# Forget-gate sums and the first head pair's score maxima, moved into the convolution part of the input projection

## The chip, the cores and the metric

The kernel runs on one core of one Trainium2 chip. The metric is the device time of one execution in microseconds; of the kernel before there are three timed runs and one more that was profiled.

## What is computed

Two layers of an encoder trunk for 1024 prompt rows and 64 sample rows that share their weights, width 1024, all in 32-bit floats. The part that the change touches is the mixer of the first layer:

```
z = x @ w_in                                   # 3 x 512 conv columns, q, k, v (512 each), 8 forget columns
y_A = a_b * conv3(a_c * a_x)                   # short causal convolution, 512 channels
logf = log_sigmoid(fl + b_f)                   # 8 heads
cum  = cumsum(logf over rows)                  # sample: over 2048 cached rows and 64 new ones
s    = q.k / 8 + cum[query] - cum[key]         # causal; softmax over keys; 8 heads of 64
o    = softmax(s) @ v
y    = concat(y_A, o) @ w_out
```

The SwiGLU mixers, the embedding gates and the whole second layer (RWKV-7) come after it and are not changed.

## The kernel before

Activations lie feature-major: a tile is 128 features by T = 1092 columns (1024 prompt, 64 sample, 4 of padding). A product with 1024 inputs is a *unit*: `split_unit` (line 425) multiplies in three rounded parts, 8 x 3 x 3 = 72 matmuls of 364 columns, into one of two sets of three PSUM banks (0 to 2 and 3 to 5). Unit n+2 waits until the readers of unit n have released its set (`read0`, `read1`). The weights of a unit come by a DMA of SyncE, and VectorE splits them ahead of the unit with `split_chunk` (line 1468: a cast and a subtraction, `wl_ready`). Every engine's program is written out by hand in order; semaphores join them. There is no planner.

The input projection runs as: 9 units for v; 8 units for q and k, copied to `B` by ScalarE; one unit with 8 rows for the forget gate (`wf`), to which VectorE adds the bias (line 1544, written to `B[0:8, 15]`); then 12 units of the convolution part, 3 for each of 4 channel tiles `c` (a_x, a_c, a_b). Their readers: ScalarE copies a_x (L1059); VectorE multiplies a_c by it (L1556), makes the three taps (L1565, L1436), and multiplies by a_b (L1571). VectorE also issues the weight splits between them: after a_x's copy, after a_c's product and after a_b's product. GpSimd stores two small pieces of each `c`, which VectorE waits for before it writes `TM[:, 1]` again.

Then comes what the change moves:

- ScalarE takes abs, exp and ln of the forget rows (L1067 to L1071). VectorE makes log f (L1436), fills a zero tile, copies the sample part (L1587), runs the cumulative sums as two scans (L1589, 1024 long, and L1590, 2112 long) and scales both by -8 (L1591, L1592); 8 partitions each. GpSimd had loaded the cached log f for it (L2024), once all units of the projection were done.
- TensorE keeps itself busy with `full_clock(16)` (16 products of 512 columns whose result nobody reads) and then runs `turn_sums` (line 533): 25 small products that turn the sums of 25 blocks of 128 rows into columns, in bank 2. ScalarE copies them to `CKT` (L1077).
- GpSimd writes both sums to DRAM, waits, and broadcasts the rows of each head back to 128 partitions as `BIAS`, one pair of heads at a time (L2042); then it loads the cache of a sample pair and prepares `QN` and `SEL`.
- `scores(0, j)` for j = 0 to 11 (line 541; L550, and L554 for the causal mask) writes q.k of pair 0 for one block of 128 queries and up to 512 keys to banks 0 and 1. `reduced(0, j)` on VectorE (line 1595, L1605) takes the running maximum of scores + `BIAS` into `TOP`, once for each of the two heads. Each side waits for the other: `scores(0, j)` waits for `s_read` of piece j-1. The pieces have, in order, 128, 256, 384, 512, 512, 128, 512, 256, 512, 384, 512 and 512 keys; j = 4, 6, 8 and 10 have no mask.
- `spread(0, 0)` after piece 3 and `spread(0, 1)` after piece 11 (line 578, L587, 16 matmul records each) spread the maxima of four query blocks over partitions into banks 0 and 1; ScalarE copies them to `MB` (L1086).
- `turned(0, 0)` (line 595, L605) is the first product of the attention loop proper. In that loop the scores of pair p + 1 run among the turned scores, exponentials and value products of pair p.

In these views L443 is the matmul of `split_unit` and L531 that of `full_clock`; L1436 is a helper of VectorE (`stt`) that many steps share.

Of the kernel before, what the change touches and what calls it, by code (L numbers as in the profile page):

```python
# [28 lines left out]
P = 128  # L29
# [110 lines left out]
def build_trunk(nc, I, O, stop=99):  # L140
    ctx = ExitStack()
    with ctx:
        def sb(name, shape, dt=F32):
            return ctx.enter_context(nc.sbuf_tensor(name, shape, dt))
# [18 lines left out]
        sb("DW", [P, 2, DOWN[0] * P])  # L163
# [42 lines left out]
        BIAS = [Af[:, SEQ * h:SEQ * h + SEQ] for h in range(HF)]  # L206
        TOP = [[Af[:, HF * SEQ + 16 * b + 8 * h:HF * SEQ + 16 * b + 8 * h + 8] for h in range(2)] for b in range(2)]
# [3 lines left out]
        CKT = Tf[:, 3200:3200 + 8 * (8 + NBLK)].rearrange("p (k h) -> p k h", h=HF)  # L211
        zcol = Tf[:, 3500:3501]
# [3 lines left out]
        o_ = 16 * T + 9 * 512  # L216
        RTOT, DUMP, SEL = (Bf[:, o_ + 512 * j:o_ + 512 * j + 512] for j in range(3))
        DUMP = [DUMP, Tf[:, 3600:3600 + 512]]
        SEL = SEL[0:HF].rearrange("p (a n) -> p a n", a=NA)
# [61 lines left out]
        def k(name):  # L281
            o, n = CST[name]
            return cst[:, o:o + n]
# [7 lines left out]
        def pset(s):  # L291
# [18 lines left out]
                 "cum_ready", "cum_out", "cum_in", "ckt_done", "ckt_ready", "mb_done", "mb_read", "x_add", "x_ready", "v_done", "r_log", "r_ready", "qn_ready", "sel_ready", "cumk_in", "kv_in2", "kv_in3", "turn_done", "stage_in", "staged", "s_done", "s_read", "p_ready", "e_ready",  # L310
# [86 lines left out]
        def _(pe):  # L397
# [125 lines left out]
            for j in range(3 * NA):  # L523
                split_unit(xh, xl)


# [6 lines left out]
            def turn_sums():  # L533
                pe.wait_ge(S["cum_ready"], 1)
                for blk in range(8 + NBLK):
                    n = P if blk < 8 + NBLK - 1 else C
                    cum = Tf[0:HF, NALL + P * blk:NALL + P * blk + n] if blk < 8 else Tf[0:HF, P * (blk - 8):P * (blk - 8) + n]
                    ins = nc.tensor.matmul(ps[0:n, 2, HF * blk:HF * blk + HF], cum, k("ident")[0:HF, 0:HF], start=True, stop=True)
                ins.then_inc(S["ckt_done"], 1)

            def scores(p, j):

                qb, n0, n = ROWS[j]
                if pieces(p, j):
                    pe.wait_ge(S["s_read"], pieces(p, j))
                if halves(p, int(j >= FIRST_HALF[0])):
                    pe.wait_ge(S["mb_read"], halves(p, int(j >= FIRST_HALF[0])))
                q, diag = P0 + P * qb, n0 + n == P * (qb + 1)
                for h, r in enumerate(HEAD):
                    ins = nc.tensor.matmul(ps[:, h, 0:n], B[r, p, q:q + P], B[r, NA + p, P0 + n0:P0 + n0 + n],  # L550
                                           start=True, stop=not diag, skip_group_check=True)
                if diag:
                    for h in range(2):
                        ins = nc.tensor.matmul(ps[:, h, n - P:n], identb[:, :], causb[:, 0:P],  # L554
                                               start=False, stop=True, skip_group_check=True)
                ins.then_inc(S["s_done"], 1)
# [439 lines left out]
        def _(act):  # L996
# [56 lines left out]
            t.skip(1)  # L1053
# [10 lines left out]
            z, e = B[0:HF, 15, :], Af[0:HF, 0:T]  # L1064
            act.wait_ge(S["dve_p"], t.up("dve_p"))
            act.wait_ge(S["mm_done"], t.val("mm_done"))
            nc.scalar.activation(e, z, ACT.Abs).then_inc(S["act_step"], 1)  # L1067
            act.wait_ge(S["act_step"], t.up("act_step"))
            nc.scalar.activation(e, e, ACT.Exp, scale=-1.0).then_inc(S["act_step"], 1)
            act.wait_ge(S["act_step"], t.up("act_step"))  # L1070
            nc.scalar.activation(e, e, ACT.Ln, bias=1.0).then_inc(S["act_p"], 1)  # L1071
            t.up("act_p")


            def turned_sums():
                act.wait_ge(S["ckt_done"], 1)
                nc.scalar.activation(CKT.rearrange("p k h -> p (k h)"), ps[:, 2, 0:HF * (8 + NBLK)],  # L1077
                                     ACT.Copy).then_inc(S["ckt_ready"], 1)
# [36 lines left out]
            turned_sums()  # L1115
# [311 lines left out]
        def _(dve):  # L1427
# [119 lines left out]

            for c in range(NA):
# [19 lines left out]
                step(nc.vector.memset(TM[:, 2, 0:PAD], 0.0))  # L1568
                s, mm, rd = t.unit()
# [5 lines left out]

            z, e = B[0:HF, 15, :], Af[0:HF, 0:T]
            nc.vector.memset(B[:, 12:16, 0:PAD], 0.0)
            nc.vector.memset(B[:, 12:16, S0 - PAD:S0], 0.0).then_inc(S["dve_p"], 1)
            t.up("dve_p")
            dve.wait_ge(S["act_p"], t.up("act_p"))  # L1580
            lf, zero = Af[0:HF, T:2 * T], Af[0:HF, 2 * T:2 * T + NALL]
            full, cum = Af[0:HF, 5000:5000 + NALL], Tf[0:HF, 0:NALL]
            cump = Tf[0:HF, NALL:NALL + SEQ]
            step(stt(lf, z, 0.0, e, ALU.min, ALU.subtract))
            step(nc.vector.memset(zero, 0.0))
            dve.wait_ge(S["cum_in"], t.up("cum_in", 16))
            step(nc.vector.tensor_copy(full[:, PAST:NALL], lf[:, S0:T]))  # L1587

            nc.vector.tensor_tensor_scan(cump, lf[:, P0:P0 + SEQ], zero[:, 0:SEQ], 0.0, ALU.add, ALU.subtract)  # L1589
            step(nc.vector.tensor_tensor_scan(cum, full, zero, 0.0, ALU.add, ALU.subtract))  # L1590
            step(nc.vector.tensor_scalar(cump, cump, -8.0, None, ALU.mult))  # L1591
            nc.vector.tensor_scalar(cum, cum, -8.0, None, ALU.mult).then_inc(S["cum_ready"], 1)  # L1592


            def reduced(p, j):

                qb, n0, n = ROWS[j]
                if j == 0:
                    dve.wait_ge(S["bias_in0"], 32 * (p + 1))
                dve.wait_ge(S["s_done"], pieces(p, j) + 1)  # L1600
                if pieces(p, j):
                    dve.wait_ge(S["s_read"], pieces(p, j))
                for h in range(2):
                    top = TOP[p % 2][h][:, qb:qb + 1]
                    ins = nc.vector.tensor_tensor_reduce(out=DUMP[h][:, 0:n], in0=ps[:, h, 0:n], in1=BIAS[2 * p + h][:, n0:n0 + n],  # L1605
                                                         scale=1.0, scalar=top if n0 else -3e38, op0=ALU.add, op1=ALU.max,
                                                         accum_out=top)
                ins.then_inc(S["s_read"], 1)
# [45 lines left out]
            for j in range(len(ROWS)):  # L1654
                reduced(0, j)
            nc.vector.memset(zcol, 0.0)
# [338 lines left out]
        def _(pool):  # L1995
# [13 lines left out]
            n_v = t.n["out_done"]  # L2009
            t.skip(8)  # L2010
# [3 lines left out]
            t.skip(1)  # L2014
            for c in range(NA):
# [8 lines left out]
            pool.dma_start(Af[0:HF, 5000:5000 + PAST], I["clogf"]).then_inc(S["cum_in"], 16)  # L2024
            pool.wait_ge(S["cum_ready"], 1)
            store(O["logf"], Af[0:HF, T:2 * T])
            pool.dma_start(d_cum, Tf[0:HF, NALL:NALL + SEQ]).then_inc(S["cum_out"], 16)
            pool.dma_start(d_cums, Tf[0:HF, 0:NALL]).then_inc(S["cum_out"], 16)
            pool.wait_ge(S["cum_out"], 32)
            pool.wait_ge(S["out_done"], t.val("out_done"))  # L2030

            d_c = d_cum.rearrange("(a h) n -> a h n", h=2)

# [4 lines left out]
            for i in range(NA):  # L2038
                if i:
                    pool.wait_ge(S["bias_in0"], 32 * i)  # L2040
                for h in range(2):
                    pool.dma_start(BIAS[2 * i + h], d_c[i:i + 1, h, :].to_broadcast([P, SEQ])).then_inc(S["bias_in0"], 16)  # L2042
# [311 lines left out]
```

## Time and profile before

| | |
|---|---|
| median of three runs | 4127.3 us (4125.62 to 4127.95) |
| profiled execution | 4123.89 us |
| its span | 4122.3 us |
| TensorE busy | 3726.8 us, 90% of the span |
| VectorE busy | 1461.3 us, 35% |
| ScalarE busy | 831.4 us, 20% |
| GpSimd busy | 203.2 us, 5% |
| mean granted clock of TensorE | 0.951 of full |

The span is the time from the first to the last instruction of the profile; the execution's own time is 1.6 us longer. The granted clock 1.00 is 2.4 GHz, and 0.50 is 1.2 GHz. An idle time in brackets at the end of a timeline row says what the engine waited for last.

### The profile page before, as it was taken

To read this page: it belongs to the slowest core of one execution; us is meant where nothing else is said; L and a number is where in the kernel's file an instruction comes from. 1 tells how busy PE (TensorE), PEld (TensorE's weight loads), DVE (VectorE), ACT (ScalarE), POOL (GpSimd) and SP (SyncE) were. 2 spreads that over 40 slices of the span, in tenths; PEclk is the share of its full clock that TensorE was granted. 3 is DMA by queue.
4 is the path that set the end of the run, shared out by engine and by line. 5 is a ranking of instruction groups with operands and counts; after the bars stand their busy time and mean duration, and the time that the engine had idled before them with its cause. 6 is when DMAs were issued, how large, how long until landed. Compare 5 with 4: busy or idle time off the path is not lost.

```text
span 4122.3 us, 64833 instructions
## 1 busy us (share of the span) xinstructions
PE 3726.8 (90%) x27922; PEld 3201.6 (78%) x27922; DVE 1461.3 (35%) x1951; ACT 831.4 (20%) x1107; POOL 203.2 (5%) x345
## 2 busy tenths in 40 slices
PE   7998899899999998878998868889797999999977
PEld 4996337789999998754564537878496999999967
DVE  3123544342212223432211645555635222222352
ACT  2000232210000001223311423333322000000021
POOL 0001000000000000000000211111100000000000
PEclk9998999999999999986999989999999999999989
DMA  2212002111121131002222652211311112112211
GB/s 87 73 53 85 21 21 76 70 45 41 46 83 48 46 124 47 29 21 107 96 74 103 258 187 54 53 45 52 139 42 69 46 36 73 62 46 87 77 37 69
DMA packets 75064, 291.43 MB, mean 71 GB/s; under 512 B 9368, under 2 KB 11688, under 8 KB 71128
## 3 DMA queue, kind: packets, MB, share of 16 engines
q0 software_dynamic: 36528, 165.56, 11.1%
q1 hardware_dynamic: 38336, 122.87, 9.6%
q8 instruction: 167, 2.74, 0.3%
q14 instruction: 33, 0.27, 0.0%
HBM read 211.77 MB, written 76.62 MB: 70 GB/s over the span
## 4 chain that ended last, share of the span: by engine, by line
PE 72%; DVE 8%; ACT 2%; issue 2%; DMA 1%; POOL 0%; DVEq 0%; ACTq 0%; POOLq 0%
PE ps L443 47%; PE ps L417 11%; DVE A L1436 2%; PE ps L836 2%; PE ps L845 2%; DVE B L1436 1%; PE ps L750 1%; PE ps L457 1%; DVE H L1517 1%; PE ps L796 1%; DVE A_r L1493 1%; PE ps L475 1%; DVE B L1900 1%; PE ps L859 1%; PE ps L823 1%
## 5 line engine op out<-in xcount | busy, mean ns | idle before, releaser
L443 PE MATMUL ps<-A_r,TM_r 128*128 128x364 f32 x2736 | 605.3, 329 | 0.0
L443 PE MATMUL ps<-H_r,W_r 128*128 128x364 f32 (+1 forms) x2616 | 576.3, 328 | 0.0
L443 PE MATMUL ps<-H_r,TM_r 128*128 128x364 f32 x2352 | 520.8, 329 | 19.0 <-DVE A_r L1493 19.0
L417 PE MATMUL ps<-B,W 128*128 128x364 f32 (+1 forms) x1488 | 469.7, 477 | 24.9 <-DVE B L1436 24.9
L443 PEld LDWEIGHTS ps<-A_r,TM_r 128*128 128x128 f32 x2736 | 476.0, 189 | 0.0
L443 PEld LDWEIGHTS ps<-H_r,W_r 128*128 128x128 f32 (+1 forms) x2616 | 453.5, 187 | 1.8
L417 PEld LDWEIGHTS ps<-B,W 128*128 128x128 f32 (+1 forms) x1488 | 282.5, 190 | 207.6 <-issue 28.7
L443 PEld LDWEIGHTS ps<-H_r,TM_r 128*128 128x128 f32 x2352 | 408.0, 188 | 23.7 <-issue 14.5
L443 PE MATMUL ps<-B_r,DW_r 128*128 128x364 f32 x2112 | 408.8, 329 | 0.0
L443 PE MATMUL ps<-B_r,W_r 128*128 128x364 f32 x1824 | 404.6, 330 | 0.0
L443 PEld LDWEIGHTS ps<-B_r,DW_r 128*128 128x128 f32 x2112 | 358.8, 188 | 0.0
L443 PEld LDWEIGHTS ps<-B_r,W_r 128*128 128x128 f32 x1824 | 319.3, 189 | 0.0
L1695 DVE TENSOR_TENSOR TM<-ps,TM 128x1092 f32<-128x1092 f32 x44 | 57.0, 1296 | 444.1 <-PE ps L443 444.1
L1477 DVE CAST TM_r<-W 128x1024 fp32r<-128x1024 f32 x114 | 78.7, 690 | 321.7 <-PE ps L443 301.9
L443 PE MATMUL ps<-B_r 128*128 128x364 f32 x768 | 152.2, 334 | 14.3 <-DVE B_r L1504 14.3
L1169 ACT ACTIVATE B_r<-TM 128x1092 f32 (+1 forms) x44 | 49.2, 1118 | 542.6 <-DVEq L1697 542.6
L475 PE MATMUL ps<-TM,cst 128*128 128x364 f32 x288 | 107.9, 533 | 55.0 <-ACT TM L1004 55.0
L443 PEld LDWEIGHTS ps<-B_r 128*128 128x128 f32 x768 | 133.8, 192 | 15.5 <-issue 15.5
L1436 DVE SCALAR_TENSOR_TENSOR B<-A,vec,TM 128x1091 f32<-128x1091 f32 x48 | 62.9, 1352 | 225.0 <-ACT TM L1228 224.9
L1478 DVE TENSOR_TENSOR W_r<-W,TM_r 128x1024 fp32r<-128x1024 f32 x114 | 139.7, 1226 | 3.9
L475 PEld LDWEIGHTS ps<-TM,cst 128*128 128x128 f32 x288 | 60.3, 216 | 103.9 <-issue 65.9
L836 PE MATMUL ps<-B 64*64 64x64 f32 x2720 | 116.3, 224 | 25.9 <-issue 12.0
(279 smaller groups left out, 4146.4 us busy)
## 6 DMA issues: line engine op xcount, KB each, us to landing
W<-in_wgu SPq DMA_DIRECT2D x88, 512.0 KB, 3.6
W<-in_wdown SPq DMA_DIRECT2D x32, 384.0 KB, 3.1
W<-in_wrkv SPq DMA_DIRECT2D x24, 512.0 KB, 3.7
W<-in_wdown SPq DMA_DIRECT2D x32, 320.0 KB, 2.9
d_h<-H POOLq DMA_DIRECT2D x16, 546.0 KB, 3.0
d_y<-TM POOLq DMA_DIRECT2D x16, 546.0 KB, 3.6
A<-d_y POOLq DMA_DIRECT2D x16, 546.0 KB, 7.8
H<-d_h POOLq DMA_DIRECT2D x2, 4368.0 KB, 22.7
```

What stands on the lines that cost most here:

```text
L417: ins = nc.tensor.matmul(ps[0:cols, NCH * s + c, 0:CH], W[0:rows, slot, j * cols:(j + 1) * cols], xs[n][0:rows, c * CH:(c + 1) * CH], star ...
L443: ins = nc.tensor.matmul(ps[0:cols, NCH * s + c, 0:CH], w[:, j * cols:(j + 1) * cols], x[k1][:, c * CH:(c + 1) * CH], start=(k1 == 0 and n ...
L457: ins = nc.tensor.matmul(ps[:, NCH * s + c, 0:CH], lhs, x[:, c * CH:(c + 1) * CH], start=True, stop=True)
L475: ins = nc.tensor.matmul(ps[:, NCH * s + c, 0:CH], k("ones"), TM[:, j % 2, c * CH:(c + 1) * CH], start=(j == 0), stop=(j == KT - 1))
L750: ins = nc.tensor.matmul(ps[:, NCH * s + c, 0:CH], W[0:rows, slot, m * P:(m + 1) * P], out[0:rows, c * CH:(c + 1) * CH], start=True, stop= ...
L836: ins = nc.tensor.matmul(ps[r, g, C * a:C * a + C], AB[c % 2][r, p, :], Ms[c % 2][r, p, :], start=True, stop=True)
L845: ins = nc.tensor.matmul(ps[r, g, 256 + C * a:256 + C * a + C], MT[r, p, :], Y[r, p, :], start=True, stop=True)
L1169: nc.scalar.activation(hi, TM[:, j, :], ACT.Copy).then_inc(S["mid_hi"], 1)
L1436: return nc.vector.scalar_tensor_tensor(out=out, in0=in0, scalar=scalar, in1=in1, op0=op0, op1=op1)
L1477: step(nc.vector.tensor_copy(wh, w))
L1478: nc.vector.tensor_tensor(Wr[:, slot, 0:n], w, wh, ALU.subtract).then_inc(S["wl_ready"], 1)
L1695: nc.vector.tensor_tensor(c3(TM[:, j, :]), pset(s), c3(TM[:, j, :]), ALU.mult).then_inc(S[f"read{s}"], 1)
```

## The change

The chain of the forget gate starts right behind the unit `wf`; the turned sums follow the third unit of the convolution part; pieces 0 to 8 of pair 0's scores follow one each of the units 4 to 12, and VectorE reduces them between its own steps; pieces 9 to 11 and both spreads follow the last unit; the 16 clock-keeping products go. Pair 0's scores use banks 6 and 7 in place of 0 and 1. Buffers move so that they can live during the projection: the sums into `B` rows 12 to 14 (where the rounded v weights had been), which `BIAS` of pair 0 overwrites once the sums are turned (so GpSimd waits for `ckt_done`); `DUMP` into `DW`; `TOP`, `CKT` and `zcol` behind `Vt`. The scans run with a broadcast zero column and, for the long one, in place. On GpSimd the load of the cached log f stands ahead of the k store, and the writes of the sums, the store of log f and pair 0's `BIAS` stand ahead of the convolution's stores; pairs 1 to 3 stay behind the projection.

```diff
@@ TensorE
             split_unit(xh, xl, cols=HF)
-            for j in range(3 * NA):
-                split_unit(xh, xl)
...
             def scores(p, j):
                 qb, n0, n = ROWS[j]
+                bank = 0 if p else 6
                 if pieces(p, j):
                     pe.wait_ge(S["s_read"], pieces(p, j))
+                else:
+                    pe.wait_ge(S["ckt_ready"], 1)
...
+            for j in range(3 * NA):
+                split_unit(xh, xl)
+                if j == 2:
+                    turn_sums()
+                if j >= 3:
+                    scores(0, j - 3)
+
             pe.wait_ge(S["read0"], t.val("read0"))
             pe.wait_ge(S["read1"], t.val("read1"))
-            full_clock(16)
-            turn_sums()
-            for j in range(len(ROWS)):
+            for j in range(3 * NA - 3, len(ROWS)):
                 scores(0, j)
-                if j == FIRST_HALF[0] - 1:
-                    spread(0, 0)
+            spread(0, 0)
             spread(0, 1)
@@ ScalarE
+            z, e = B[0:HF, 15, :], DWf[0:HF, 0:T]
+            s, mm, rd = t.unit()
+            act.wait_ge(S[f"read{s}"], rd)
+            nc.scalar.activation(e, z, ACT.Abs).then_inc(S["act_step"], 1)
+            act.wait_ge(S["act_step"], t.up("act_step"))
+            nc.scalar.activation(e, e, ACT.Exp, scale=-1.0).then_inc(S["act_step"], 1)
+            act.wait_ge(S["act_step"], t.up("act_step"))
+            nc.scalar.activation(e, e, ACT.Ln, bias=1.0).then_inc(S["lf_e"], 1)
             for c in range(NA):
+                if c == 1:
+                    turned_sums()
@@ VectorE
             split_chunk()
+            lf, e = B[0:HF, 15, :], DWf[0:HF, 0:T]
+            step(nc.vector.memset(zcol, 0.0))
+            dve.wait_ge(S["lf_e"], 1)
+            step(stt(lf, lf, 0.0, e, ALU.min, ALU.subtract))
+            dve.wait_ge(S["cum_in"], t.up("cum_in", 16))
+            step(nc.vector.tensor_copy(full[:, PAST:NALL], lf[:, S0:T]))
+            nc.vector.tensor_tensor_scan(cump, lf[:, P0:P0 + SEQ], zcol[0:HF].to_broadcast([HF, SEQ]), 0.0, ALU.add,
+                                         ALU.subtract)
+            step(nc.vector.tensor_tensor_scan(full, full, zcol[0:HF].to_broadcast([HF, NALL]), 0.0, ALU.add, ALU.subtract))
+            step(nc.vector.tensor_scalar(cump, cump, -8.0, None, ALU.mult))
+            nc.vector.tensor_scalar(full, full, -8.0, None, ALU.mult).then_inc(S["cum_ready"], 1)
...
             for c in range(NA):
                 s, mm, rd = t.unit()
                 dve.wait_ge(S[f"read{s}"], rd)
                 split_chunk()
+                if c:
+                    reduced(0, 3 * c - 3)
...
                 step(nc.vector.memset(TM[:, 2, 0:PAD], 0.0))
+                if c:
+                    reduced(0, 3 * c - 2)
...
                 if c < NA - 1:
                     split_chunk()
+                if c:
+                    reduced(0, 3 * c - 1)
...
             dve.wait_ge(S["ckt_ready"], 1)
-            for j in range(len(ROWS)):
+            for j in range(3 * NA - 3, len(ROWS)):
                 reduced(0, j)
@@ GpSimd
             n_v = t.n["out_done"]
+            pool.dma_start(full[:, 0:PAST], I["clogf"]).then_inc(S["cum_in"], 16)
...
+            pool.wait_ge(S["cum_ready"], 1)
+            pool.dma_start(d_cum, cump).then_inc(S["cum_out"], 16)
+            pool.dma_start(d_cums, full).then_inc(S["cum_out"], 16)
+            store(O["logf"], B[0:HF, 15, :])
+            pool.wait_ge(S["cum_out"], 32)
+            pool.wait_ge(S["ckt_done"], 1)
+            bias(0)
+            pool.wait_ge(S["out_done"], t.val("out_done"))
+            pool.sem_inc(S["logf_out"], 1)
             for c in range(NA):
...
-            for i in range(NA):
-                if i:
-                    pool.wait_ge(S["bias_in0"], 32 * i)
...
+            for i in range(1, NA):
+                pool.wait_ge(S["bias_in0"], 32 * i)
+                bias(i)
```

## Rows read from the trace of the kernel before

**Rows 1.** Windows of all engines; conv projection, then the gap before the turned scores.

```profile
core 0: us, PE busy (x) PEld busy (x) DVE busy (x) ACT busy (x) POOL busy (x), PEclk, DMA share, GB/s
212.00:356.40 144.40, 144.36 (x868) 143.89 (x866) 46.05 (x54) 4.33 (x4) 4.43 (x8) 1.00 0.15 44
...
384.10:428.40 44.30, 28.80 (x99) 13.82 (x99) 13.02 (x49) 1.36 (x2) 7.53 (x16) 0.54 0.36 120
356.40:428.40 72.00, 52.91 (x180) 29.90 (x180) 26.33 (x59) 4.70 (x5) 10.64 (x22) 0.65 0.28 92
```

**Rows 2.** Timeline: start, us, engine, line, form, count; end of projection to turned sums.

```profile
356.46 1.29 DVE L1571 TENSOR_TENSOR B<-ps,TM 128x1092 f32<-128x1092 f32 x1 [6.81 <-PE ps L443]
...
357.81 14.00 PE L531 MATMUL ps<-cst 128*128 128x512 f32 x32 [1.46 <-DVE B L1571]
...
361.37 1.28 DVE L1436 SCALAR_TENSOR_TENSOR A<-B,A 8x1092 f32<-8x1092 f32 x1 [3.46 <-ACT A L1071]
...
372.70 1.25 DVE L1592 TENSOR_SCALAR TM<-TM 8x2112 f32<-8x2112 f32 x1
...
374.00 10.20 PE L538 MATMUL ps<-cst,TM 8*128 8x8 f32 x50 [2.19 <-DVE TM L1592]
```

**Rows 3.** Timeline: scores and spreads of pair 0 in the same gap.

```profile
395.34 3.53 PE L587 MATMUL ps<-cst,A 128*128 128x128 f32 x16 [1.40 <-DVE A L1605]
...
400.05 0.33 PEld L550 LDWEIGHTS ps<-B 64*128 64x128 f32 x4 [1.37 <-issue]
...
413.99 1.65 PE L550 MATMUL ps<-B 64*128 64x384 f32 x4 [1.41 <-DVE A L1605]
...
417.22 2.08 PE L550 MATMUL ps<-B 64*128 64x512 f32 x4 [1.26 <-DVE A L1605]
...
420.71 2.08 PE L550 MATMUL ps<-B 64*128 64x512 f32 x4 [1.41 <-DVE A L1605]
...
424.64 3.78 PE L587 MATMUL ps<-cst,A 128*128 128x128 f32 x16 [1.52 <-DVE A L1605]
...
428.35 1.53 PE L605 MATMUL ps<-B 64*128 64x512 f32 x4
```

**Rows 4.** Windows of PE: granted clock in the gap.

```profile
356.40:357.80 1.40, 0.00 (x0) 1.00 0.02 6
...
371.80:374.00 2.20, 0.01 (x2) 1.00 0.00 0
374.00:376.00 2.00, 2.00 (x12) 0.65 0.13 18
...
395.30:398.90 3.60, 3.53 (x16) 0.56 0.34 98
398.90:400.00 1.10, 0.00 (x0) 1.00 0.92 294
...
402.60:404.40 1.80, 1.12 (x6) 0.50 0.99 410
```

**Rows 5.** Timeline of VectorE and ScalarE: first conv units.

```profile
214.59 1.23 DVE L1478 TENSOR_TENSOR W_r<-W,B_r 128x1024 fp32r<-128x1024 f32 x1
...
224.58 1.09 ACT L1059 ACTIVATE TM<-ps 128x1092 f32<-128x1092 f32 x1 [22.69 <-PE ps L443]
...
226.43 1.23 DVE L1478 TENSOR_TENSOR W_r<-W,TM_r 128x1024 fp32r<-128x1024 f32 x1
...
236.56 1.30 DVE L1556 TENSOR_TENSOR TM<-ps,TM 128x1092 f32<-128x1092 f32 x1 [8.90 <-PE ps L443]
```

**Rows 6.** Timeline: a score piece and a spread at full clock.

```profile
438.86 0.81 PE L550 MATMUL ps<-B 64*128 64x384 f32 x4
...
439.81 0.65 PE L633 MATMUL ps<-TM,B 128*64 128x256 f32 x4
...
576.63 2.05 PE L587 MATMUL ps<-cst,A 128*128 128x128 f32 x16 [1.52 <-DVE A L1605]
```

**Rows 7.** DMA issues in the gap: engine, count, KB each, us to landing.

```profile
A<-d_cum POOLq DMA_DIRECT2D x8, 512.0 KB, 4.7
```

More of the change, by code:

```diff
@@ L205, in build_trunk @@
         Hf = H[:, :, :].rearrange("p a n -> p (a n)")
-        BIAS = [Af[:, SEQ * h:SEQ * h + SEQ] for h in range(HF)]
-        TOP = [[Af[:, HF * SEQ + 16 * b + 8 * h:HF * SEQ + 16 * b + 8 * h + 8] for h in range(2)] for b in range(2)]
+        BIAS = [Bf[:, 12 * T + SEQ * h:12 * T + SEQ * h + SEQ] if h < 2 else Af[:, SEQ * h:SEQ * h + SEQ] for h in range(HF)]
+        full, cump = Bf[0:HF, 12 * T:12 * T + NALL], Bf[0:HF, 12 * T + NALL:12 * T + NALL + SEQ]
+        DWf = DW[:, :, :].rearrange("p a n -> p (a n)")
+        o_ = 16 * T + 9 * 512
+        TOP = [[Bf[:, o_ + 16 * b + 8 * h:o_ + 16 * b + 8 * h + 8] for h in range(2)] for b in range(2)]
         QN = Af[:, HF * SEQ + 32:HF * SEQ + 32 + NA * P].rearrange("p (a n) -> p a n", a=NA)
@@ L215, in build_trunk @@
         cumk = Hf[0:HF, 2 * SEQ:2 * SEQ + NALL]
[L216 to L219, printed above, removed]
+        RTOT = Bf[:, o_ + 256:o_ + 768]
+        DUMP = [DWf[:, 512 * j:512 * j + 512] for j in range(2)]
+        SEL = Bf[0:HF, o_ + 1024:o_ + 1536].rearrange("p (a n) -> p a n", a=NA)
         KV = [Af[:, 0:2 * PAST], Af[:, 2 * PAST:4 * PAST], Hf[:, 2 * SEQ + NALL:2 * SEQ + NALL + 2 * PAST], Af[:, 0:2 * PAST]]
@@ L536, in turn_sums @@
                     n = P if blk < 8 + NBLK - 1 else C
-                    cum = Tf[0:HF, NALL + P * blk:NALL + P * blk + n] if blk < 8 else Tf[0:HF, P * (blk - 8):P * (blk - 8) + n]
-                    ins = nc.tensor.matmul(ps[0:n, 2, HF * blk:HF * blk + HF], cum, k("ident")[0:HF, 0:HF], start=True, stop=True)
+                    cum = cump[:, P * blk:P * blk + n] if blk < 8 else full[:, P * (blk - 8):P * (blk - 8) + n]
+                    ins = nc.tensor.matmul(ps[0:n, 6, HF * blk:HF * blk + HF], cum, k("ident")[0:HF, 0:HF], start=True, stop=True)
                 ins.then_inc(S["ckt_done"], 1)
@@ L1546, in _, with reduced @@
             split_chunk()
+            lf, e = B[0:HF, 15, :], DWf[0:HF, 0:T]
[9 more added lines that the diff above has]
+            nc.vector.tensor_scalar(full, full, -8.0, None, ALU.mult).then_inc(S["cum_ready"], 1)
+            def reduced(p, j):
+                qb, n0, n = ROWS[j]
+                bank = 0 if p else 6
+                if j == 0:
+                    dve.wait_ge(S["bias_in0"], 32 * (p + 1))
+                dve.wait_ge(S["s_done"], pieces(p, j) + 1)
+                if pieces(p, j):
+                    dve.wait_ge(S["s_read"], pieces(p, j))
+                for h in range(2):
+                    top = TOP[p % 2][h][:, qb:qb + 1]
+                    ins = nc.vector.tensor_tensor_reduce(out=DUMP[h][:, 0:n], in0=ps[:, bank + h, 0:n], in1=BIAS[2 * p + h][:, n0:n0 + n],
+                                                         scale=1.0, scalar=top if n0 else -3e38, op0=ALU.add, op1=ALU.max,
+                                                         accum_out=top)
+                ins.then_inc(S["s_read"], 1)
             for c in range(NA):
@@ L1574, in _ @@
                     split_chunk()
[L1576 to L1608, printed above, removed]
+                if c:
+                    reduced(0, 3 * c - 1)
             def reduced_cache(p, j):
@@ L2014, in _, with bias @@
             t.skip(1)
+            d_c = d_cum.rearrange("(a h) n -> a h n", h=2)
+            def bias(i):
+                for h in range(2):
+                    pool.dma_start(BIAS[2 * i + h], d_c[i:i + 1, h, :].to_broadcast([P, SEQ])).then_inc(S["bias_in0"], 16)
+            pool.wait_ge(S["cum_ready"], 1)
[7 more added lines that the diff above has]
+            pool.sem_inc(S["logf_out"], 1)
             for c in range(NA):
```

51 lines of the change are left out of this document (18 added, 33 removed).

## The prediction

> **What bounds the kernel now.** I read the page first: TensorE is busy for 90% of the span, so only time in which it waits, runs at half clock or works for nothing can be won. The table by slices dips in the fourth and fifth of 40; the windows place that dip between the projection and the attention. In the 144.4 us of the convolution part TensorE is busy throughout at a granted clock of 1.00 while VectorE works for 46 us and ScalarE for 4. The 72.0 us behind it are the opposite: TensorE is busy 52.9 us, 14 of them on products that nobody reads, at a mean clock of 0.65 [rows 1, 2].
>
> The timeline of that gap has two parts. The first is a chain of small steps on other engines: the last unit ends about 0.1 us before VectorE's read at 356.46, so at 356.35; ScalarE's three steps end at about 361.3, VectorE's sums at 373.95, and TensorE turns them from 374.00 to 384.1 [rows 2]. The second is a ping-pong. Each piece of scores waits for VectorE's reduction of the piece before: a piece of 512 keys takes 2.08 us on TensorE but comes every 3.49 us [rows 3]. Two spreads stand in it, and the turned scores start at 428.35 [rows 3]. The baseline of the sum is thus 428.35 - 356.35 = 72.0 us, from the end of the last unit to `turned(0, 0)`. Everything behind that point keeps its order and waits only for things that move with it, so the gain is 72.0 less what the new order puts in its place.
>
> **What the change takes off the path.** The chain of ScalarE, VectorE and GpSimd moves beside the projection's matmuls. Is there room? VectorE's split at 214.59 ends at 215.8; ScalarE's steps start before that, and by [rows 2] they take 3.4 us, so they end near 217.5. VectorE's part took 373.95 - 361.37 = 12.6 us (with a zero fill that goes, which I leave in as reserve): to 230.1. What is queued behind it on VectorE is the split that follows a_x's copy; it ended at 227.66 before [rows 5] and now ends near 232.1. The unit that needs it starts when the second unit is done, at 236.45 (the read at 236.56 less 0.1) [rows 5]. Slack 4.3 us, so the cost is nothing; without it, the excess would be paid in full. No row shows a scan with a broadcast operand: were the whole chain to take half as long again, 6.3 us, TensorE would wait 2.0. Bounds 0 and 2.0; I take 0, since the same instructions run on the same data.
>
> GpSimd issues the writes of the sums and of log f near 228 and then stands before `ckt_done`, near 256. Queued behind that are pair 0's `BIAS` and the small stores of c = 0, which before left behind VectorE's product at 236.56 [rows 5]. `BIAS` lands 4.7 us after its issue [rows 7], so near 262, and the first reduction wants it after unit 4, near 269. VectorE wants the stores gone before it writes `TM[:, 1]` again, near 282. SyncE's weight queue isn't passed by anything and has 12 us per unit. All of this costs 0. The three later `BIAS` pairs start at the end of the projection, now as the first DMAs there; pair 1's is down 5 us later, and is wanted only in the attention loop, 20 us on. The removed clock-keeping products lay under the chain: removing them is worth 0 by itself, and the clock is the next point.
>
> **What the change puts on TensorE inside the projection.** TensorE has no idle time there, so each product added lengthens it.
>
> - The turned sums, 50 records. They took 10.20 us, nearly all at half clock [rows 2, 4]. A spread, equally made of short products behind weight loads, takes 3.53 us at half clock and 2.05 at full [rows 3, 6], so at full clock they would take 10.20 x 2.05 / 3.53 = 5.9 us. But these products are 8 columns wide. In the trace the clock was 1.00 through 2.2 us of idling, and fell 0.6 us into the turned sums (0.65 over 2 us is 0.6 us at full), 2.8 us after the last wide product; it then stayed at 0.50 through 9.5 us in which TensorE counts as fully busy [rows 2, 4]. I read that as: 8-column products do not hold the clock. So I expect it to fall about 2.8 us into the sums here too: 2.8 us do 47%, the rest takes 0.53 x 10.2 = 5.4 us, and the next unit starts at half clock. The spread at 395.34 brought the clock back by its own end, 3.5 us [rows 3, 4]; a unit that runs so long at half loses 1.75 us. Sum 9.9; I take 9.5. Bounds 5.9 (clock holds) and 10.2 + 1.7 = 11.9.
> - Pieces 0 to 7 of the scores. All twelve pieces hold TensorE for 28.8 - 3.5 - 3.8 = 21.5 us at half clock [rows 1, 3]. The first eight have 2688 of the 4608 key columns: 12.5 us, at full clock 6.3. By a piece of 384 keys in the attention loop at full clock, 439.81 - 438.86 = 0.95 us [rows 6], it is 2688 / 384 x 0.95 = 6.7. I take 6.7; bounds 6.3 and 8.
> - Seams. A score product behind a unit, or a unit behind a score product, may wait for a weight load: no row shows this pair. Ten places, between 0 and 0.2 us: 1.0, bounds 0 and 2. The waits themselves are met: each reduction has a whole unit of 12 us in which to finish, and adds at most 1.4 us to a VectorE that is idle two thirds of the time [rows 1, 3].
>
> Together 17.2 us in place of nothing.
>
> **What stays behind the projection.** Piece 8 runs beside VectorE's last product, so it costs nothing. VectorE starts 0.1 us after the unit, takes 1.29 [rows 2], then reduces piece 8 in 3.49 - 2.08 = 1.4 [rows 3]: piece 9 starts after 2.9 us. At half clock pieces 9, 10 and 11 take 3.23, 3.49 and 3.93 us, the first spread with ScalarE's copy 400.05 - 395.34 = 4.71, the second 428.35 - 424.64 = 3.71 [rows 3]: with the 2.9 that is 22.0. At full clock the products' share halves: 2.2, 2.45, 2.7, 3.2 and 2.05 [rows 3, 6], sum 15.5. Where does the clock stand? In the same ping-pong it had come back at 398.9 and was gone again by 402.6, after a gap of 1.1 us and a single piece [rows 3, 4]. So I take piece 9 at full clock, 10 and 11 and the first spread at half, and the second between the two (2.9): 2.9 + 2.2 + 3.49 + 3.93 + 4.71 + 2.9 = 20.1.
>
> The Trainium skill speaks for the other reading: its page "TensorE: Matmul & The Clock Gate", section "Why this matters for your kernels", has the clock drop for idle gaps between bursts that are longer than any that remain here; by it the sum would be 5.9 + 6.7 + 1.0 + 15.5, and the rival below is that case. The trace disagrees: its clock stood at 0.50 in a stretch whose gaps were 1.4 us, and through a stretch without gaps.
>
> **Sum.** 17.2 + 20.1 = 37.3 us in place of 72.0: 34.7 us less. The profiled execution took 4123.9 us, so its like would take 4089.2. It lies 3.4 us under the median of the timed runs, 4127.3; put on their footing the forecast is 4092.6, say 4092.5. With every best bound the gain is 72.0 - (5.9 + 6.3 + 0 + 15.5) = 44.3 us, with every worst one 72.0 - (11.9 + 8 + 2 + 2 + 22.0) = 26.1: 4083 to 4101. That is the forecast's own range.
>
> **Rivals.**
>
> - *The clock holds* through the turned sums and behind the projection. For it: 1.00 through the 1.4 us gap at 356.4 and the 2.2 us gap at 371.8 [rows 4]. Against it: the fall at the turned sums and the one before 402.6. The sum is then 5.9 + 6.7 + 1.0 + 15.5 = 29.1, the gain 42.9, the time 4084.4.
> - *Every inserted piece of scores costs the clock.* It uses 64 rows of the array for each head. Then each of the eight takes 0.85 us more and leaves 1.75 us lost in the next unit, 21 us in all: gain 14, time 4113. For it: in the gap pieces did not hold the clock. Against it: there they made up 60% of the time with nothing between; here each follows 12 us of full work, and 1.4 us of pure idling didn't lower the clock [rows 4].
> - *VectorE's chain becomes the bound (slower).* The place is the split before the third unit, with 4.3 us of slack. Every microsecond above that stops TensorE. It ends slower than before if the chain takes more than 12.6 + 4.3 + 34.7 = 51.6 us, four times what it took; at 55 us the time is 4131. At twice its time it costs 8 us, 4101. For it: VectorE's place in the order is now fixed ahead of a weight split. Against it: nothing but the operands' places and form differs from what took 12.6.
> - *The inserted work disturbs the projection otherwise*, by a reduction that holds a split, or by the `BIAS` broadcasts beside the weight loads, some 10 us in all: 4102. Against it: the slack above.
>
> **How the numbers follow.** Forecast 60%, the clock holding 20%, each piece costing the clock 8%, other disturbance 9%, VectorE's chain at a cost that matters 2%, of which slower 1%; 1% for no change that could be seen. The range 4082 to 4106 holds the forecast, the clock holding and most of the disturbance; it leaves out the case of 4113 and what lies beyond it, and a part of the tails, since single runs of before differ by 2 us. What this kernel's measurement can tell is about 0.2%, 8 us: faster 0.97, within 0.02, slower 0.01.
>
> **What the profile after would show.** The last unit should end 17 us later than before, near 373.5, and `turned(0, 0)` start near 393.7. PEclk in the window of the turned sums should be under 0.8 and the unit behind them should begin at matmuls of twice the length; eight other pieces should stand at 1.00. Pieces 9 to 11 should come every 3.2 to 3.9 us at 0.50. L538 shorter than 6 us would prove my reading of the narrow products wrong; any wait of TensorE for `W_r` or VectorE inside the twelve units would prove the slack wrong; and a `turned(0, 0)` start that moved by other than the total time moved would mean that later stages matter.

## The result and the profile after

| | before | after |
|---|---|---|
| median of the runs, us | 4129.35 (4121.87 to 4135.2, 19 runs) | 4120.45 (4110.03 to 4129.98, 19 runs) |
| profiled execution, us | 4123.89 | 4129.98 |
| its span, us | 4122.3 | 4128.4 |
| mean granted clock | 0.951 | 0.945 |

The ratio of after to before is 0.9975, with a 95% interval of 0.9967 to 0.9983: faster by 8.9 us. Forecast were 34.7 us and a time between 4082 and 4106. So the sign was right, and the size and the range were wrong. The profiled execution of after was the slowest of its runs, which is why its span lies above before's.

The windows of after, cut at the steps at which [rows 1] cut before (columns as there: projection, gap, attention loop, all that lies between it and the recurrence of layer 2, that recurrence, the rest):

```profile
core 0: us, PE busy (x) PEld busy (x) DVE busy (x) ACT busy (x) POOL busy (x), PEclk, DMA share, GB/s
214.00:375.40 161.40, 161.40 (x964) 155.13 (x961) 63.43 (x93) 8.07 (x9) 7.03 (x13) 0.98 0.16 47
375.40:392.00 16.60, 10.86 (x52) 6.03 (x52) 6.59 (x19) 1.02 (x1) 6.43 (x13) 0.79 0.59 181
392.00:661.70 269.70, 247.92 (x1705) 118.80 (x1704) 137.28 (x336) 80.87 (x155) 6.80 (x11) 0.96 0.11 37
661.70:2434.30 1772.60, 1607.66 (x7704) 1349.26 (x7704) 558.20 (x534) 358.84 (x337) 82.07 (x150) 0.94 0.25 85
2434.30:2911.70 477.40, 409.31 (x10146) 375.13 (x10145) 240.59 (x540) 161.98 (x400) 67.04 (x92) 0.92 0.17 45
2911.70:4128.40 1216.70, 1122.96 (x6418) 1061.68 (x6418) 408.49 (x384) 184.09 (x171) 31.62 (x60) 0.96 0.20 66
```

And the stages of before behind the gap:

```profile
428.40:693.00 264.60, 242.01 (x1705) 115.15 (x1705) 137.39 (x336) 80.86 (x155) 5.67 (x7) 0.98 0.08 29
693.00:2464.90 1771.90, 1605.31 (x7702) 1346.20 (x7702) 558.29 (x534) 358.70 (x337) 82.03 (x150) 0.94 0.24 85
2464.90:2911.50 446.60, 386.39 (x10146) 355.44 (x10145) 239.48 (x540) 163.04 (x400) 66.78 (x91) 0.97 0.18 48
2911.50:4122.30 1210.80, 1114.27 (x6418) 1057.00 (x6418) 408.77 (x384) 184.39 (x171) 31.66 (x60) 0.97 0.20 66
```

The turned scores start at 392.04 in place of 428.35, 36.3 us earlier; the forecast had 34.7. The gain is there, and is lost again in stages with the same matrix work (x10146 in both, in the recurrence), whose kernel text did not change:

| stage | before | after | difference |
|---|---|---|---|
| to `turned(0, 0)` | 428.4 | 392.0 | -36.4 |
| attention loop | 264.6 | 269.7 | +5.1 |
| to the recurrence of layer 2 | 1771.9 | 1772.6 | +0.7 |
| recurrence of layer 2 | 446.6 | 477.4 | +30.8 |
| rest | 1210.8 | 1216.7 | +5.9 |
| span | 4122.3 | 4128.4 | +6.1 |

The recurrence takes 30.8 us more; of these, 22.9 are TensorE's busy time at a clock that fell from 0.97 to 0.92, and 7.9 are idle time. These are two single executions, and after's is its slowest: the same kernel once more (after2, below) takes 466.8 us in the recurrence, 20.2 more than before. The last row is within what varies: over the kernels below that stage takes 1209.8 to 1216.8 us, with no pattern that I could tie to an edit.

TensorE's waits in the recurrence, after (waiting engine and line, releaser: total us, times, longest us):

```profile
PE ps L841 <- issue: 32.5, 16, 3.3
PE ps L841 <- ACT B L1331: 10.3, 14, 0.8
PE ps L801 <- DVE B L1908: 6.2, 4, 2.5
```

The same of before, where L796 is L801 and L836 is L841:

```profile
PE ps L796 <- DVE B L1900: 24.7, 16, 2.5
PE ps L836 <- issue: 12.0, 10, 3.7
PE ps L836 <- ACT B L1327: 10.2, 14, 0.8
```

"issue" is time in which no semaphore held TensorE. It grew ahead of one line (the level product of the recurrence) by 20.5 us, while the waits for VectorE at another line shrank by 18.5, probably because TensorE came later to them. One such stall of after, in TensorE's timeline (start, us, engine, line, form, count, idle time before and its releaser):

```profile
2490.98 0.53 PE L841 MATMUL ps<-B 64*64 64x64 f32 x11
2493.78 0.58 PE L841 MATMUL ps<-B 64*64 64x64 f32 x5 [2.27 <-issue]
2494.15 1.12 PE L850 MATMUL ps<-TM 64*64 64x64 f32 x16
```

And TensorE's windows around it (window, length, busy, granted clock, DMA share, GB/s):

```profile
2490.00:2492.00 2.00, 1.50 (x41) 1.00 1.02 283
2492.00:2494.00 2.00, 0.22 (x4) 0.85 0.15 33
2494.00:2504.00 10.00, 9.27 (x143) 0.52 0.02 3
2504.00:2510.00 6.00, 6.00 (x190) 1.00 0.01 3
```

TensorE stops in the middle of a group of 16 equal matmuls, after 11 of them, for 2.27 us. Behind that the clock stands at 0.52 for 10 us, in which the engine is busy 93% of the time. Groups of 16 (L850) take 1.12 us there and 0.68 at full clock (at 2489.22), so one such stall costs its 2.3 us and some 10 x (1 - 0.68 / 1.12) = 4 us more. In the whole recurrence the clock stood at half for 78.5 us after and 30.7 us before; half of the difference, 23.9 us, is the growth of the busy time.

What stops it? The DMA view of this stretch has 87 transfers of the instruction queue, with 1.43 MB, 16 KB each:

```profile
q8 instruction: 87, 1.43, 1.3%
```

The times of these transfers against TensorE's idle times of over 1 us ahead of the level product's line (L841, and its like in the other kernels; cuts are marked), worked out from the traces (us from the start):

```
kernel  idle from  to       long   transfer began  landed   landed ahead of the restart
...
after   2491.5     2493.8   2.27   2491.1          2492.3   1.5
after   2546.3     2547.6   1.28   2544.8          2546.0   1.6
after   2572.0     2574.2   2.16   2571.5          2572.7   1.5
...
after   2604.2     2606.5   2.27   2603.9          2605.1   1.4
...
stalls over 1 us / of these, ended 1.2 to 1.8 us after a transfer landed:
after 15 / 12, b46 13 / 10, a64 14 / 10, before 4 / 1, a18 5 / 1
```

A transfer comes every 5.5 us on the average (87 in 477.4), so a stretch of 0.6 us behind its landing would hold one stall in nine by chance.

### The profile page after: what moved, and what is told of

Read it like the earlier page. It is cut to its first block, busy times and chain, and to the rows that moved or that the text cites. A ratio compares the mean times of both kernels' runs of the same rounds, so it can differ in the third digit from the quotient of the medians.

```text
span 4128.4 us, 64760 instructions
## 1 busy us (share of the span) xinstructions
PE 3743.2 (91%) x27890; PEld 3221.0 (78%) x27890; DVE 1459.6 (35%) x1950; ACT 830.2 (20%) x1108; POOL 203.5 (5%) x345
## 4 chain that ended last, share of the span: by engine, by line
PE 74%; DVE 7%; issue 2%; ACT 2%; DMA 1%; POOL 0%; DVEq 0%; ACTq 0%; POOLq 0%
PE ps L445 47%; PE ps L419 11%; DVE A L1440 2%; PE ps L841 2%; PE ps L850 2%; PE ps L459 2%; PE ps L755 1%; DVE B L1440 1%; PE ps L801 1%; DVE H L1521 1%; DVE A_r L1497 1%; PE ps L477 1%; PE ps L864 1%; PE ps L890 1%; PE ps L828 1%
## 5 line engine op out<-in xcount | busy, mean ns | idle before, releaser
L841 PE MATMUL ps<-B 64*64 64x64 f32 x2720 | 119.4, 226 | 46.5 <-issue 32.5
L841 PEld LDWEIGHTS ps<-B 64*64 64x64 f32 x2720 | 101.6, 141 | 52.8 <-issue 51.0
```

The costliest lines, as they stand in the source:

```text
L841: ins = nc.tensor.matmul(ps[r, g, C * a:C * a + C], AB[c % 2][r, p, :], Ms[c % 2][r, p, :], start=True, stop=True)
```

## The experiments

The theories. *Place of the code*: the change made TensorE's program 72 instructions shorter ahead of the attention loop (the 16 clock-keeping products have two records and two weight loads each, [rows 2] count x32, which is 64; and there are 8 wait instructions fewer). Whatever is loaded in blocks of 16 KB then cuts the recurrence at other instructions, and at some places TensorE runs dry. *Phase*: the same work 36 us earlier meets the clock and the other DMA traffic at another moment. To tell them apart I pad TensorE's program, far from the recurrence, with products whose result nobody reads. Each has 8 columns and, as the 25 turned sums have 50 records [rows 2], 4 instructions.

The Trainium skill ("Runtime: NRT & Kernel Launch", section "Instruction fetch mechanics") says that instructions come in 16 KB blocks of 256, which the sequencer fetches while it works on the block before. By it a shift by 256 must change nothing, and a shift by 184 is the one by -72.

The expectations count in "chunks", the 17 steps of the recurrence without its beginning: their time is some 30 us under that of the recurrence in the tables here.

**The code's place, at the kernel's start: a18, a64, a32, a25, a10 on after, b46 and b64 on before.** The edit, with N = 18, 64, 32, 25, 10, 46, 64:

```diff
             pe.wait_ge(S["setup"], 96)
+            for _ in range(N):
+                nc.tensor.matmul(ps[0:8, 7, 0:8], k("ident")[:, 0:8], k("ident")[:, 0:8], start=True, stop=True)
             norm_direct()
```

a18 (back to before's place): 

> The kernel after with 18 narrow products (8 x 8, 72 TensorE instructions) ahead of the first norm, where TensorE idles 13 us; result unused. TensorE's code behind them then stands where it stands in the kernel before. Theory A (the gain of 34 us in the first layer is real and is lost in the recurrence of the second layer because TensorE's code there starts 72 instructions earlier, and stalls on instruction loading, 2.2 us at a time, fall on other places): the stalls go, the 17 chunks take 416 us again instead of 444, total 4088 to 4098. Theory B (the recurrence is slower because the whole stage comes at another phase of the clock's or the DMAs' own time): the phase is that of the kernel after, so the chunks take about 440 us and the total stays 4112 to 4125.

a64: 

> The kernel after with 64 such products, 256 instructions, which is 16 KB, the size of one transfer of the instruction queue. Theory A in its strict form (only the position within a 16 KB block counts): the same as the kernel after, chunks 440 us, total 4112 to 4125. Theory B: also as after. If position counts, but not modulo 16 KB, the chunks take another time, 416 to 450.

a32: 

> The kernel after with 32 such products, 128 instructions, half a block. Theory A: another position, so another number of stalls; chunks between 416 and 450 us and the total between 4088 and 4130, unlike the kernel after if stalls depend on position. Theory B: 4112 to 4125.

b46 (before, at after's place): 

> The kernel before with 46 such products, 184 instructions = 256 - 72, so that its code stands within the 16 KB blocks where that of the kernel after does. Theory A: the recurrence gets the stalls of the kernel after, chunks about 444 instead of 416 us, total 4150 to 4160. Theory B: unchanged, 4123 to 4135.

b64: 

> The kernel before with 64 narrow products at the start, 256 instructions = 16 KB. If only the position within a 16 KB block counts: as the kernel before, chunks 416 to 420 us, ratio 1.000 +- 0.001. If the absolute position counts: another time, up to 30 us above.

a10: 

> The kernel after with 10 narrow products, 40 instructions: its recurrence stands 32 instructions ahead of where that of the kernel before does. Theory A says only that the pattern of stalls is one of its own; if the good place is narrow, some 10 us above 4092, if it is wide, 4092.

a25: 

> The kernel after with 25 narrow products, 100 instructions: 28 behind the place of the kernel before, between the good place (72, chunks 418 us) and the poor one (128, 434 us). In between: 4092 to 4112.

after2 (after unchanged, beside b64, a10 and a25 on one chip): 

> The kernel after, unchanged, beside the next three on the same chip, since the chips differ by some microseconds. Every theory: stalls of TensorE before the first product of the level step (some 30 us in the recurrence) and a total some 20 to 28 us above that of the kernel with code in place, 4110 to 4120.

**The same shift in other ways: a18r and aw144.** a18r has the 18 products of a18 just ahead of the recurrence (in front of `heads`), so that everything before it keeps after's place. aw144 has no product, but waits that have long been met, 144 of them, which make 72 instructions:

```diff
             pe.wait_ge(S["setup"], 96)
+            for _ in range(144):
+                pe.wait_ge(S["setup"], 96)
             norm_direct()
```

a18r: 

> As the kernel after, with the 18 narrow products (72 instructions) just ahead of the recurrence in place of the start, so that only the code from there on is moved. Theory A (position of the recurrence's code): chunks 416 to 420 us, total 4090 to 4096 as with the products at the start. Rival (the position of the code of the stages between, from the projection on, had its share): chunks as there, but the total several us above 4096.

aw144: 

> The kernel after with 144 waits of TensorE on a semaphore value long reached (72 instructions, two waits each) in place of the 18 narrow products: the same length of code without any product. Theory A (length of code ahead of the recurrence): as with 18 products, 4090 to 4096. Rival (the early products themselves change something, as the clock at the start): as the kernel after, 4112 to 4125.

**Measured.** "Place" is that of the recurrence in TensorE's program against before's. The half clock is that of the recurrence; the last three columns come from the profiled execution.

| kernel | place | median us (runs) | ratio to before (95%) | recurrence | half clock | attention loop |
|---|---|---|---|---|---|---|
| before | 0 | 4129.35 (19) | 1 | 446.6 | 30.7 | 264.7 |
| b64 | +256 | 4127.69 (11) | 1.0003 (0.9994 to 1.0012) | 447.3 | 30.7 | 264.7 |
| b46 | +184 | 4141.77 (5) | 1.0038 (1.0025 to 1.0051) | 465.9 | 58.0 | 270.5 |
| after | -72 | 4120.45 (19) | 0.9975 (0.9967 to 0.9983) | 477.4 | 78.5 | 269.7 |
| after2 | -72 | 4113.63 (11) | 0.9971 (0.9962 to 0.9981) | 466.8 | 68.3 | 262.7 |
| a64 | +184 | 4106.83 (5) | 0.9959 (0.9946 to 0.9972) | 461.6 | 54.6 | 264.4 |
| a10 | -32 | 4113.35 (5) | 0.9962 (0.9949 to 0.9974) | 463.5 | 47.8 | 268.2 |
| a25 | +28 | 4100.59 (5) | 0.9935 (0.9922 to 0.9947) | 459.5 | 41.0 | 264.4 |
| a32 | +56 | 4114.67 (12) | 0.9974 (0.9965 to 0.9983) | 465.0 | 27.3 | 268.2 |
| a18 | 0 | 4092.43 (5) | 0.9924 (0.9911 to 0.9936) | 448.8 | 34.1 | 269.8 |
| a18r | 0 | 4093.25 (5) | 0.9918 (0.9904 to 0.9931) | 445.1 | 27.3 | 264.4 |
| aw144 | 0 | 4089.07 (6) | 0.9916 (0.9901 to 0.9931) | 447.7 | 34.1 | 262.7 |

Each ratio is to before's runs on the same chip; their medians were 4124.3 (a18, a64, a32, b46), 4125.18 (a18r, aw144, c1, c2) and 4126.37 us (the other four).

What follows. At before's place the recurrence takes 445.1 to 449.5 us, in seven kernels (the two below among them), with or without the change, with the padding at the start or right ahead of it, made of products or of waits. Away from it it takes 459.5 to 477.4, in six kernels, again with or without the change. b46 is the hardest test of *phase*: before, 46 tiny products longer, loses 19.3 us in a stage some 2400 us later; b64, with more of the same, loses nothing. That also shows the period: 256 instructions on, all is as before. *Phase* falls: b46 and b64 start the recurrence within 2.5 us of each other (2469.1 and 2466.6), and a18 starts it within 0.1 us of after (2434.4 and 2434.3) and ends it 28.5 us sooner. By the Trainium skill's figure of 256, too, the shifts of 184 and -72 are the same, and both of them show the same stalls ahead of L841. Their times in the recurrence still spread from 461.6 to 477.4 us; but one and the same kernel (after and after2) differs by 10.6 there, 6.4 in busy time at a lower clock and 4.2 in idle time, which no experiment here explains.

Four totals missed what theory A had expected. b46 came to 4141.77 (4150 to 4160 expected), a64 to 4106.83 (4112 to 4125), a10 to 21 us above a18 (some 10 at most), aw144 to 1 us under its range. The first two had taken after's one profile, with 30.8 us lost in the recurrence, as typical; they lose 19.3 and 15.0.

The waits of a18 in the recurrence (L843 and L803 are L841 and L801) are before's:

```profile
PE ps L803 <- DVE B L1910: 24.8, 16, 2.5
PE ps L843 <- issue: 12.3, 10, 3.8
```

Those of b46 (L838, L798) are after's:

```profile
PE ps L838 <- issue: 30.0, 16, 4.0
...
PE ps L798 <- DVE B L1902: 6.7, 6, 2.5
```

The cleanest pair is after2 and aw144, though on two chips: the profiled executions took 4107.58 and 4087.44 us, and 19.1 of these 20.1 us lie in the recurrence. The places between (a10, a25, a32) don't follow one curve: a32 is 16.2 us slower than a18 in the recurrence although its clock stood at half for less time.

**Where the stalls stand in the code.** A part of the recurrence is a loop, whose branch instruction stands three times in TensorE's trace. Counting TensorE's records in the traces (products, weight loads, register and semaphore instructions) from such a branch to each stall gives the stall's place in the code. Here are those of over 0.7 us between the first branch and the second, without the one right behind the branch:

```
kernel  place  instructions from the branch to the stall      with the place added, remainder by 256
before  0      77 (L811)                                      77
after   -72    1178, 3738, 5018 (L841), 2969 (L875)           82, 82, 82, 81
b46     +184   1176, 2456, 5016 (L838)                        80, 80, 80
a10     -32    110 (L866), 1133, 2413, 3693 (L902)            78, 77, 77, 77
```

So, to within a few instructions, the stalls stand whole blocks of 256 apart, on whatever line lies there, and the padding moves them by its own length. It is so in all fourteen traces. In their recurrences TensorE has 162 idle times of over 0.5 us that no semaphore ended. Of these, 30 stand within 40 instructions behind one of the first two passes of the branch. The other 132 all lie within 4 instructions of one remainder (252 before the first pass, 80 between it and the third, 48 behind that; the count starts at the recurrence's first instruction and anew at each pass). It also shows why one shift does so much: a step of the recurrence is 1280 instructions long, five blocks, so a border that falls on a bad line does so in step after step. And it accounts for a part of a10 and a32, whose stalls are shorter and ahead of other lines. A line of TensorE's waits in a10:

```profile
PE ps L902 <- issue: 7.1, 5, 1.8
```

All "issue" waits of TensorE in the recurrence together are 16.4 to 17.9 us in the traces at before's place, 43.6 in after, 38.4 in after2, 39.5 in b46, 34.5 in a64, 26.9 in a10 and 25.4 in a32. Only a25, with 18.4, has hardly more of them than before and is still 12.9 us slower.

**Which part of the change gives the gain: c1_chain and c2_split**, both on a18. c1_chain leaves the chain and the turned sums inside the projection and puts all twelve pieces of scores behind it:

```diff
                 if j == 2:
                     turn_sums()
-                if j >= 3:
-                    scores(0, j - 3)
...
-            for j in range(3 * NA - 3, len(ROWS)):
+            for j in range(len(ROWS)):
                 scores(0, j)
```

(VectorE's reductions move with them.) 

> With the 18 products (code in place): only the forget gate's chain and the turned sums stay inside the projection; all twelve pieces of pair 0's scores come behind it. The nine pieces then take the 25.1 us that they took in the ping-pong before (384.13 to 413.99 less the spread's 4.71), in place of some 8 us inside: 17 us more than 4092.4, 4107 to 4110. If the clock held in the ping-pong, 7 us less, 4101.

Measured: 4109.7 us (4106.78 to 4113.64, 6 runs), ratio 0.9959 (0.9947 to 0.997); the recurrence takes 446.8 us, that of its place. `turned(0, 0)` starts at 408.10 in place of 391.5 in a18, 16.6 us later, and the medians differ by 17.3 (on two chips). So about half of the local gain is the chain with its turned sums, and half the nine pieces.

c2_split has the turned sums in two halves, 13 blocks behind the second unit and 12 behind the third:

```diff
-                if j == 2:
-                    turn_sums()
+                if j in (1, 2):
+                    turn_sums(j - 1)
```

> With the 18 products (code in place): the turned sums are cut in two, 13 blocks behind the second unit and 12 behind the third, with a unit of wide products between. My reading, that their 8-column products let the clock fall only when they last long enough: each half (3.0 us) stays at full clock, the next unit starts at full clock, and 3 us are won, 4089.5. Rival (any such stretch costs the clock): twice a fall, 3 to 5 us lost, 4096.

Measured: 4095.64 us (4093.89 to 4097.65, 5 runs), ratio 0.9925 (0.9913 to 0.9938): not told apart from a18, and not the 4089.5 of my reading. The two halves in TensorE's timeline, each with the start of the unit behind it:

```profile
237.32 3.06 PE L539 MATMUL ps<-cst,B 8*128 8x8 f32 x26
240.32 0.77 PE L445 MATMUL ps<-H_r,TM_r 128*128 128x364 f32 x3
...
252.48 2.82 PE L539 MATMUL ps<-cst,B 8*128 8x8 f32 x24
255.24 0.77 PE L445 MATMUL ps<-H_r,B_r 128*128 128x364 f32 x3
```

And the granted clock around them (columns as in TensorE's windows above):

```profile
238.00:240.00 2.00, 2.00 (x20) 1.00 0.00 0
240.00:242.00 2.00, 2.00 (x14) 1.00 0.15 37
...
254.00:256.00 2.00, 2.00 (x16) 1.00 0.00 0
256.00:258.00 2.00, 2.00 (x9) 0.54 0.64 174
258.00:260.00 2.00, 2.00 (x9) 0.61 1.06 281
```

The first half and the unit behind it stood at full clock, as my reading had it. The second ended at full clock too, and yet the unit behind it ran at half for some 3 us. The clock fell once: not twice, as in the rival, and not never, as in my reading. That the total came near the rival's 4096 does not bear the rival out. `turned(0, 0)` came 1.8 us sooner than in a18, at 389.8, and the stages behind gave most of it back, 0.7 us in the attention loop (270.5) and 0.7 in the recurrence (449.5).

## Why the prediction was wrong, point by point

**The step that failed** is the one under the baseline: "Everything behind that point keeps its order and waits only for things that move with it, so the gain is 72.0 less what the new order puts in its place". The order was kept and no new semaphore wait arose; but what stands behind also depends on where its code lies. The forecast was 34.7 us; 36.3 were there at `turned(0, 0)`, and at the kernel's end 8.9 were left in the median. The term for what stands behind was put at nothing, and the recurrence alone took 30.8 us more in after's profile and 20.2 in after2's. With the code put back to its place (a18, a18r, aw144) the gain is 31.9, 31.9 and 36.1 us against before on the same chip. The forecast had named the sign to look for, a start of the turned scores that moves by other than the total, and that is what came; but its rivals all lay in the region of the change, and no part of the range held a loss outside it.

**The chain costs nothing: right.** VectorE in after:

```profile
219.91 1.28 DVE L1440 SCALAR_TENSOR_TENSOR B<-B,DW 8x1092 f32<-8x1092 f32 x1 [2.12 <-ACT DW L1072]
...
221.44 2.28 DVE L1558 TENSOR_TENSOR_SCAN B<-B 8x1024 f32<-8x1024 f32 x1
223.65 4.52 DVE L1560 TENSOR_TENSOR_SCAN B<-B 8x2112 f32<-8x2112 f32 x1
...
230.81 1.23 DVE L1482 TENSOR_TENSOR W_r<-W,TM_r 128x1024 fp32r<-128x1024 f32 x1
```

Execution of after is about 2.0 us behind by here (the split of [rows 5] at 214.59 stands at 216.56; over all the kernels here it stands between 213.9 and 216.6). The split ends at 232.0, which is 230.1 in before's time; the forecast was 232.1. The scans with the broadcast operand are inside that. TensorE waits for nothing within the twelve units: it is busy 161.40 of 161.40 us.

**Turned sums: right, with the fall of the clock later than forecast.** TensorE's timeline, after:

```profile
250.41 7.22 PE L536 MATMUL ps<-cst,B 8*128 8x8 f32 x50
...
257.56 1.28 PE L445 MATMUL ps<-H_r,B_r 128*128 128x364 f32 x3
```

And its windows:

```profile
252.00:254.00 2.00, 2.00 (x20) 1.00 0.00 0
254.00:258.00 4.00, 4.00 (x21) 0.53 0.00 0
258.00:260.00 2.00, 2.00 (x8) 0.50 0.44 57
260.00:262.00 2.00, 2.00 (x11) 0.73 0.83 311
```

They hold TensorE for 7.15 us to the next unit, and that unit takes 13.8 us (to 271.32) in place of 12.0: 8.9 together, forecast 9.5. The clock fell inside them, some 3.8 us in (0.53 over the four microseconds from 254) where the forecast had 2.8, though the engine counts as fully busy; the rival in which it holds (5.9) is out.

**Pieces and seams: right.** The twelve units with all that is between them grew by 375.33 - 356.35 - 2.0 = 17.0 us; the forecast was 17.2. Without the turned sums' 8.9 these are 8.1 us, for 6.7 + 1.0 = 7.7. No piece took the clock away.

**The tail: mis-sized, 20.1 forecast, 16.7 measured** (375.33 to 392.04). The timeline, TensorE and ScalarE:

```profile
378.23 0.92 PE L551 MATMUL ps<-B 64*128 64x384 f32 x4 [1.77 <-DVE B L1575]
...
380.71 2.08 PE L551 MATMUL ps<-B 64*128 64x512 f32 x4 [1.35 <-DVE B L1575]
...
384.20 2.08 PE L551 MATMUL ps<-B 64*128 64x512 f32 x4 [1.41 <-DVE B L1575]
386.21 0.39 PE L555 MATMUL ps<-causb,identb 128*128 128x128 bf16 x2
386.40 2.48 PE L588 MATMUL ps<-cst,B 128*128 128x128 f32 x16
...
388.92 1.02 ACT L1091 ACTIVATE H<-ps 128x1024 f32<-128x1024 f32 x1 [38.45 <-PE ps L588]
390.09 2.02 PE L588 MATMUL ps<-cst,B 128*128 128x128 f32 x16 [1.21 <-ACT H L1091]
392.04 1.13 PE L606 MATMUL ps<-B 64*128 64x512 f32 x4
```

Pieces 9 to 11 stand as forecast: piece 9 at full clock, 10 and 11 at 0.5, 3.5 us apart. The 3.4 us lie in the spreads. The first starts at 386.40, right behind the last piece's mask at 386.21, and not behind its reduction, which I had put ahead of it (1.4 us, [rows 3]): the scores have banks 6 and 7 now and the spreads 0 and 1, and the first spread needs none of the last maxima. And the clock came back during it, so it took 2.48 and the second 2.02 us, for 3.5 and 2.9. Up to `turned(0, 0)` the account is closed by this: 0.2 and 3.4 us less than forecast and the 2.0 us of the late start make the 1.6 us between 34.7 and 36.3.

## To carry to other kernels

A gain at one place is only as sure as the stages behind it, and in a program as long as this one those can depend on the count of instructions ahead of them: after an edit, compare the stages that were not touched first, by windows, and read the "issue" rows of TensorE's waits in them. If a stage of short matmuls has changed by per cents, count the instructions between its stalls (here whole multiples of 256), pad the engine's program by a few dozen passed waits and look again; 144 of them turned this change from 0.25% into 0.84%. And price a change by what `turned(0, 0)` or its like does, but widen the range by what such a stage can lose, here 13 to 31 us.

## What the runs showed of the hardware

- **Code loading isn't always hidden.** The transfers of instructions are 16 KB each. In the recurrence TensorE stood still at borders of 256 instructions (the 132 stalls above), in after for 1.3 to 2.7 us ahead of L841, until 1.2 to 1.8 us after a transfer had landed. The Trainium skill's page "Runtime: NRT & Kernel Launch", in the section cited above, has the fetch run beside the work; here, in groups of 64-column matmuls of 0.04 us each, some borders are crossed with a stall all the same, and the measurement decides. That the recurrence's time depends on the code's place, with 256 instructions giving the same again, is shown by b46, b64, a18, a18r and aw144. That it is the loading which stops TensorE is inferred, from the times of the transfers and from where in the code the stalls stand; no run changed the loading by itself.
- **The recurrence's loop pays at its branch.** Behind each of the first two passes, in all fourteen traces, TensorE stood idle for 3.0 to 4.3 us, until 2.0 to 2.2 us after a transfer of instructions had landed.
- **A stall of 2.3 us can cost more in clock than in waiting**: behind the one at 2491.5 the clock stood at 0.52 for 10 us of 93% busy time, some 4 us lost.
- **The attention loop has more than one time for the same work**: 262.7, 264.4, 264.7, 268.2, 269.7 or 270.5 us, with 6 to 22 us at half clock. Kernels of one place show different ones (264.7 in before, 269.8 in a18), the same kernel did (269.7 in after, 262.7 in after2), and a kernel without the change shows 270.5 too (b46). So it is no effect of the change; what picks the value stays open. So does why after and a64, with the same stalls, differ by 16 us in the recurrence (and after and after2 by 10.6), and why a25 is slower than a18 with hardly more of them.
